# Parts of two projection units inside the end of the last head, and query units ahead of gate units, in a two-layer decoder step on 8 cores

## The chip, the cores and the metric

The kernel runs on the 8 cores of one Trainium2 chip (two dies, cores 0 to 3 and 4 to 7). Every core runs the same program on its own 64 prompt tokens, on the 192-token window and the history ahead of them, and on one sample sequence of 4 tokens. No core talks to another. The metric is the device time of the slowest core, in microseconds (us).

## The reference

The model has two layers: one of gated linear attention (GLA, 4 heads of 256 key and 512 value columns), then one of windowed softmax attention (8 key/value heads, 32 query heads of 64 columns), which reads keys and values projected once from the output of layer one. Cut to what matters:

```
# layer one
h = rmsnorm(x, norm_a);  q, k, v, gate, glr = split(h @ w_in_a)       # 2048 -> 6160 columns
o, S = gla_recurrence(q, k, v, decay(glr), s0)                        # per head
x = x + (rmsnorm(o, onorm) * silu(gate)) @ w_out_a                    # 2048 x 2048
# shared keys and values
k_sh, v_sh = split(rmsnorm(x, norm_kv) @ w_kv)                        # 2048 x 1024
# layer two
h = rmsnorm(x, norm_b);  q, gate = split(h @ w_in_b)                  # 2048 x 4096
o = softmax_with_sink(q, k_sh, v_sh, window=128)
x = x + (o * silu(gate)) @ w_out_b                                    # 2048 x 2048
y = rmsnorm(x, norm_f)
```

The states S of layer one, for the prompt and for the sample sequences, are outputs too.

## The kernel before

All weights are cut into 60 **units** of 256 output columns (2 MB in float32), numbered in the order in which they are multiplied. Units 0 to 23 are layer one's inputs (per head q, k, gate, v, gate, v), 24 to 31 are `outa` (w_out_a), 32 to 35 keys and values, 36 to 51 layer two's inputs (`qb`, `gateb`, here mixed: q0 to q4, g0, q5, g1, q6, g2, q7, g3 to g7), 52 to 59 `outb`.

Every product is made from float16 halves. A unit's weights are scaled by a power of two, found from their sum of squares, and split into a high part and a low part. So each unit needs: its load (SyncE's queue, two halves of 1 MB); for units below 36 two squares on ScalarE (`stat(u)`, L897), a sum over partitions on TensorE (`total(u)`, L492) and a scale on VectorE (`scale(u)`); the high part (`high(u)` on ScalarE, L909, and for most units its first half on VectorE, L1309); the low part on VectorE (`split(u)`, L1313, two halves); then 96 matmuls on TensorE (high by high, high by low, low by high). The input is split likewise: for `outa` the gated head outputs `O` become `H_OA`, after one scale found from the sum of their squares (`og_total`, `og_scaled`).

Each engine runs a list written out by hand, and semaphores tie the lists together. `total(u + 1)` stands ahead of unit u's matmuls on TensorE, and `stat(u + 2)` stands in unit u on ScalarE. Three raw buffers and two more in freed memory hold loaded weights, and the loads stand on SyncE in one fixed order. After the load of unit 27 that order has `states_out(3)`, which waits for head 3's new prompt state (`s_new`) and sample state (`s0_new`), and only then come the loads of units 28 and on.

A head's end (`finish`) runs inside the next head's jobs: transposes, `history_state`, `outputs`, `output_norm`, `window_state`, `sample_state` on TensorE, in float32. Head 3, the last, has no next head: its end stands alone, between the last job of layer one and unit 24.

In layer two, one loop pass of VectorE for unit u makes the row maxima of a pending head, splits unit u + 1, gates a finished head's output, and normalises the probabilities. `SCORES_OF`, `PROBS_OF`, `OUT_OF`, `GATED_OF` say after which unit a head's scores, transposed probabilities, output and gating come. The sample sequence is head number 8 of that row; its output (`sample_out`, 18 products) stands ahead of unit 51. After the last gate, the gated outputs `OB` are squared, scaled and split before unit 52 can start.

Of the kernel before, what the change touches and what calls it, by code (L numbers as in the profile page):

```python
# [9 lines left out]
P = 128  # L10
DM = 2048
NK = DM // P
SEQ, META, DT = 512, 16, 4
# [10 lines left out]
LIVE = DT + WIN  # L24
# [52 lines left out]
SCORES_OF, PROBS_OF, OUT_OF, GATED_OF, _gated = {}, {}, {}, {}, []  # L77
for _g in range(KV + 1):
    _scores = (QB[_g] if _g < KV else QB[-1] + 1) + 1
    _out = max([_scores + 3] + _gated[_g - 2:_g - 1])  # L80
    SCORES_OF[_scores], PROBS_OF[_scores + 2], OUT_OF[_out] = _g, _g, _g
    if _g < KV:
        _gated.append(max(_out, GB[_g]) + 1)
        GATED_OF[_gated[-1]] = _g
# [54 lines left out]

HI_EXP = 0x7F800000  # L140
# [57 lines left out]
def build(nc, I, O_):  # L198
# [6 lines left out]
    with ctx:  # L205
# [17 lines left out]
        VC = sb("VC", [P, NVEC + 2 * KV + 1])  # L223
# [7 lines left out]
        OSUM = sb("OSUM", [P, 4])  # L231
        OG_SUMS = ((0, 2, 0), (2, 3, 1), (3, HEADS, 3))
# [84 lines left out]

        def vec(name, n, p0=0, p1=P):
            return VC[p0:p1, VEC[name] + n:VEC[name] + n + 1]

# [53 lines left out]
        x1_in, sq1_step, sq1_total, rs1_step = sem("x1_in"), sem("sq1_step"), sem("sq1_total"), sem("rs1_step")  # L374
        xo_ready, rs_own_ready = sem("xo_ready"), sem("rs_own_ready")
# [6 lines left out]
        p_ready, pt_done, pt_kept, pv_done, ob_gated = sem("p_ready"), sem("pt_done"), sem("pt_kept"), sem("pv_done"), sem("ob_gated")  # L382
        ob_sum, ob_total, ob_scaled, ob_hi, ob_ready = sem("ob_sum"), sem("ob_total"), sem("ob_scaled"), sem("ob_hi"), sem("ob_ready")
# [7 lines left out]
        def all_low(engine):  # L391

            engine.wait_ge(h_ready, NK - len(LOW_BY_DVE))
            engine.wait_ge(h_ready_dve, len(LOW_BY_DVE))

# [84 lines left out]
        def _(pe):  # L480
# [33 lines left out]
            def job(j):  # L514
# [3 lines left out]
                if j >= BANKS:  # L518
                    pe.wait_ge(*freed(j - BANKS))
# [5 lines left out]
                for k in range(NK):  # L525
                    if j == FIRST[u] and k in (0, NK // 2):
                        pe.wait_ge(w_ready, 2 * u + (2 if k else 1))
                    if j == FIRST[U_OUTA] and k % 4 == 0:
                        pe.wait_ge(oa_ready, k // 4 + 1)
# [6 lines left out]
                last.then_inc(proj_done, 1)  # L536

# [139 lines left out]
            def outputs(h):  # L677
# [5 lines left out]
                for pair in range(2):  # L683
                    for v in (2 * pair, 2 * pair + 1):
# [11 lines left out]
                    last.then_inc(o_done, 1)  # L696
# [24 lines left out]

            first_jobs(3)
            for h in range(HEADS):
                s = 0 if h else CT
                for u in range(6 * h, 6 * h + 6) if h else range(1, 6):
                    for j in unit_jobs(u):
# [7 lines left out]
                        if s in FILL_AT:  # L734
                            rows(h, FILL_AT[s])
                        s += 1
            for s in range(6):
                finish(HEADS - 1, s)


            pe.wait_ge(og_sum, len(OG_SUMS))
            pe.wait_ge(att_kept, NLEV * HEADS)
            for n, (_, _, c) in enumerate(OG_SUMS):
                last = mm(XP[1][:, 0:1], ones[:], OSUM[:, c:c + 1], start=(n == 0), stop=(n == len(OG_SUMS) - 1))
            last.then_inc(og_total, 1)
            for u in range(U_OUTA, U_KV):
                for j in unit_jobs(u):
                    job(j)
                    if j == FIRST[U_OUTA] + 1:
                        sample_state(HEADS - 1)  # L750
                    elif j == LAST[U_OUTA + 1]:
# [55 lines left out]
            def window_out(g):  # L807
                pe.wait_ge(pt_kept, 2 * g + 2)
                if g >= 2:
                    pe.wait_ge(ob_gated, g - 1)  # L810
# [24 lines left out]
            def sample_out():  # L835
                pe.wait_ge(pt_kept, 2 * KV + 2)
                pe.wait_ge(ob_gated, KV - 1)
                pe.wait_ge(vc_in, 16)
                for m in range(KV + 1):
# [6 lines left out]
                last.then_inc(pv_done, 1)  # L846


            for u in range(U_B, U_OUTB):
                if OUT_OF.get(u) == KV:  # L850
                    sample_out()
# [4 lines left out]
                for steps, window, sample in ((PROBS_OF, window_probs, sample_probs), (SCORES_OF, window_scores, sample_scores),  # L856
                                              (OUT_OF, window_out, sample_out)):
                    if u in steps:
                        if steps[u] < KV:
                            window(steps[u])  # L860
                        elif sample is not sample_out:
                            sample()

# [20 lines left out]
        def _(act):  # L884
# [117 lines left out]
            def unit_part(j):  # L1002
# [9 lines left out]
                if j == FIRST[u] and u + 1 < NU and u != U_KV:  # L1012
                    high(u + 1)
                if u == U_KV - 1:
# [104 lines left out]

            def finish(h, s):  # L1120
# [26 lines left out]
            def gated_squares(n):  # L1147
                a, b, c = OG_SUMS[n]
                act.wait_ge(og_ready, b)
                act.wait_ge(*((og_sum, n) if n else (w_stat, 2 * TURN[U_B + U_OUTA - 1] + 2)))  # L1150
                x = O[:, VT * a:VT * b, :].rearrange("p k t -> p (k t)")
                A(junk[:, 0:VT * (b - a) * LIVE], x, ACT.Square, accum_out=OSUM[:, c:c + 1]).then_inc(og_sum, 1)


            for s in range(5):
                finish(HEADS - 1, s)
                if s in (1, 2):
                    gated_squares(s - 1)
            gated_squares(2)
            act.wait_ge(proj_done, FIRST[U_OUTA])  # L1160
            act.wait_ge(og_scaled, 1)
# [617 lines left out]
```

## Time and profile before

| what | value |
|---|---|
| median of 3 runs | 903.76 us (900.06 to 912.5) |
| the profiled execution | 891.75 us, span of its slowest core (7) 889.8 us |
| spans of the 8 cores | 871.2 to 889.8 us |
| TensorE busy | 804.3 us, 90% |
| ScalarE busy | 592.9 us, 67% |
| VectorE busy | 538.8 us, 61% |

All times below are those of core 7 in the profiled execution, in us from the start of its span. The stages of core 7: layer one's heads to 571, head 3's end to 613, `outa` to about 692, keys and values to about 730, the query and gate units to about 843, `outb` and the last norm to the end. "Granted clock" is the share of TensorE's full clock that the chip let it have in a stretch: 1.00 is 2.4 GHz, 0.50 is 1.2 GHz.

### The profile page before, as it was taken

To read this page: it belongs to the slowest core of one execution; us is meant where nothing else is said; L and a number is where in the kernel's file an instruction comes from. 1 tells how busy PE (TensorE), PEld (TensorE's weight loads), DVE (VectorE), ACT (ScalarE), POOL (GpSimd) and SP (SyncE) were. 2 spreads that over 40 slices of the span, in tenths; PEclk is the share of its full clock that TensorE was granted. 3 is DMA by queue.
4 is the path that set the end of the run, shared out by engine and by line. 5 is a ranking of instruction groups with operands and counts; after the bars stand their busy time and mean duration, and the time that the engine had idled before them with its cause. 6 is when DMAs were issued, how large, how long until landed. Compare 5 with 4: busy or idle time off the path is not lost.

```text
span 889.8 us, 19108 instructions; the slowest of 8 cores (871.2 to 889.8 us)
## 1 busy us (share of the span) xinstructions
PE 804.3 (90%) x8129; PEld 661.3 (74%) x8129; DVE 538.8 (61%) x758; ACT 592.9 (67%) x907; POOL 175.5 (20%) x130
## 2 busy tenths in 40 slices
PE   3789899999989999999999999998998898988786
PEld 1347788977778877787977688665997897767675
DVE  4894746422838332856321858006998969999487
ACT  4667787736575846585845586714579669889395
POOL 0680311210203010211110111001798110000000
PEclk9999999997999999999996999966999899989689
DMA  9905768473377582488371378721897678999750
GB/s 273 339 23 189 261 230 267 160 236 80 120 264 265 196 285 75 159 286 266 144 278 61 121 259 299 248 105 46 258 355 240 248 260 280 338 335 335 277 191 27
DMA packets 29812, 193.11 MB, mean 217 GB/s; under 512 B 3308, under 2 KB 5484, under 8 KB 7680
## 3 DMA queue, kind: packets, MB, share of 16 engines
q1 hardware_dynamic: 29312, 190.19, 62.3%
q0 software_dynamic: 416, 1.70, 0.7%
q8 instruction: 64, 1.05, 0.5%
q14 instruction: 20, 0.16, 0.1%
HBM read 186.46 MB, written 5.93 MB: 216 GB/s over the span
## 4 chain that ended last, share of the span: by engine, by line
PE 58%; DVE 17%; issue 8%; DMA 8%; ACT 8%; SPq 1%; POOL 0%; DVEq 0%; ACTq 0%
PE PB L533 11%; PE PB L534 11%; PE PB L535 11%; DVE w_lo_t L1313 8%; DMA raw<-in_w 7%; ACT w_hi_t L909 2%; PE YP L674 2%; PE XP L644 2%; DVE AR L1335 2%; PE YP L692 2%; DMA AR<-in_xT 2%; ACT junk L897 2%; DVE w_hi_t L1309 1%; PE T L482 1%; PE PB L509 1%
## 5 line engine op out<-in xcount | busy, mean ns | idle before, releaser
L533 PE MATMUL PB<-H,w_hi_t 128*128 128x266 f16 (+1 forms) x1376 | 367.1, 267 | 6.1 <-ACT AR L957 2.9
L534 PE MATMUL PB<-H,w_hi_t 128*128 128x266 f16 (+1 forms) x1376 | 368.7, 268 | 0.0
L535 PE MATMUL PB<-H,w_lo_t 128*128 128x266 f16 (+1 forms) x1376 | 365.4, 266 | 0.0
L897 ACT ACTIVATE junk<-raw 128x2048 bf16<-128x2048 f32 x114 | 217.5, 1908 | 73.3 <-DMA raw<-in_w 70.3
L1313 DVE SCALAR_TENSOR_TENSOR w_lo_t<-raw,SCL,w_hi_t 128x2048 f16<-128x2048 f32 x66 | 155.2, 2389 | 6.1 <-ACT w_hi_t L909 5.0
L533 PEld LDWEIGHTS PB<-H,w_hi_t 128*128 128x128 f16 x1376 | 134.3, 98 | 27.5 <-issue 8.6
L535 PEld LDWEIGHTS PB<-H,w_lo_t 128*128 128x128 f16 x1376 | 136.1, 99 | 14.4
L534 PEld LDWEIGHTS PB<-H,w_hi_t 128*128 128x128 f16 x1376 | 134.6, 98 | 14.4
L1657 POOL TENSOR_SCALAR SCL<-SCL,XS 128x1 f32<-128x1 f32 x28 | 36.6, 1307 | 449.4 <-DVE SCL L1260 449.4
L509 PE MATMUL PB<-AR,w_hi_t 128*128 128x68 f16 x768 | 85.2, 202 | 12.3 <-DVE w_lo_t L1313 9.9
L909 ACT ACTIVATE w_hi_t<-raw,SCL 128x2048 f16<-128x2048 f32 x34 | 68.0, 2000 | 40.6 <-DVE SCL L1260 40.3
L509 PEld LDWEIGHTS PB<-AR,w_hi_t 128*128 128x128 f16 x768 | 77.0, 102 | 17.9 <-issue 9.5
L511 PE MATMUL PB<-AR,w_lo_t 128*128 128x68 f16 x768 | 84.8, 201 | 2.3 <-issue 2.3
L510 PE MATMUL PB<-AR,w_hi_t 128*128 128x68 f16 x768 | 85.0, 204 | 0.0
L1446 DVE TENSOR_TENSOR AR<-AR 128x784 f32<-128x784 f32 x4 | 3.9, 976 | 130.1 <-ACT AR L1118 130.1
L511 PEld LDWEIGHTS PB<-AR,w_lo_t 128*128 128x128 f16 x768 | 77.5, 104 | 2.3 <-issue 2.3
L510 PEld LDWEIGHTS PB<-AR,w_hi_t 128*128 128x128 f16 x768 | 77.4, 102 | 0.0
L1313 DVE SCALAR_TENSOR_TENSOR w_lo_t<-raw,EARLY_SCL,w_hi_t 128x2048 f16<-128x2048 f32 x30 | 69.7, 2348 | 5.8 <-ACT w_hi_t L909 5.6
L1659 POOL TENSOR_SCALAR SCL<-SCL 128x1 f32<-128x1 f32 x36 | 63.7, 1770 | 3.2
L909 ACT ACTIVATE w_hi_t<-raw,EARLY_SCL 128x2048 f16<-128x2048 f32 x30 | 58.7, 1994 | 2.4 <-issue 2.4
L1313 DVE SCALAR_TENSOR_TENSOR w_lo_t<-H,EARLY_SCL,w_hi_t 128x2048 f16<-128x2048 f32 x18 | 41.8, 2347 | 3.3 <-ACT w_hi_t L909 3.2
L1309 DVE TENSOR_SCALAR w_hi_t<-raw,SCL 128x2048 f16<-128x2048 f32 x32 | 42.7, 1335 | 1.6 <-DVE SCL L1260 0.5
(236 smaller groups left out, 1234.1 us busy)
## 6 DMA issues: line engine op xcount, KB each, us to landing
raw<-in_w SPq DMA_DIRECT2D x144, 1024.0 KB, 9.1
H<-in_w SPq DMA_DIRECT2D x24, 1024.0 KB, 9.3
AR<-in_xT SPq DMA_DIRECT2D x4, 1064.0 KB, 11.7
AR<-in_s SPq DMA_DIRECT2D x4, 512.0 KB, 6.4
out_state_prompt<-AR SPq DMA_DIRECT2D x4, 512.0 KB, 10.7
out_state_sample<-AR SPq DMA_DIRECT2D x4, 512.0 KB, 10.9
AR<-in_xT SPq DMA_DIRECT2D x1, 1568.0 KB, 7.9
CST<-in_consts SPq DMA_DIRECT2D x1, 940.0 KB, 22.5
```

What stands on the lines that cost most here:

```text
L509: mm(bank, w_high, high, start=(k == 0 and c == 0), stop=False, skip_group_check=True)
L510: mm(bank, w_high, low, start=False, stop=False, skip_group_check=True)
L511: last = mm(bank, w_low, high, start=False, stop=(k == NK - 1), skip_group_check=True)
L533: mm(bank, w_high, high, start=(k == 0), stop=False)
L534: mm(bank, w_high, low, start=False, stop=False)
L535: last = mm(bank, w_low, high, start=False, stop=(k == NK - 1))
L897: A(junk[:], x, ACT.Square, accum_out=sums).then_inc(w_stat, 1)
L909: A(w_hi_t[:, u % 2, ks, :], RAWS[SLOT[place]][:, ks, :], ACT.Copy, scale=scl(u, 0)).then_inc(w_hi, 1)
L1309: TS(w_hi_t[:, u % 2, ks, :], source[:, ks, :], scl(u, 0), None, ALU.mult).then_inc(w_hi_dve, 1)
L1313: STT(out=w_lo_t[:, u % 2, ks, :], in0=source[:, ks, :], scalar=scl(u, 0), in1=w_hi_t[:, u % 2, ks, :], op0=ALU.mult, op1=ALU.subtract).th ...
L1657: G.tensor_scalar(scl(u, 3), scl(u, 2), of, factor, ALU.mult, ALU.mult).then_inc(us_step, 1)
L1659: G.tensor_scalar(scl(u, 4), scl(u, 3), -1.0, None, ALU.mult).then_inc(us_ready, 1)
```

## The change

Two edits are made together.

**Head 3's end.** Units 24 and 25 are cut into quarters of 24 matmuls (`outa_part`), over 4 of the 16 input blocks each. Blocks 0 to 11 belong to heads 0 to 2, and blocks 12 to 15 to head 3. The scale of `O` no longer waits for head 3's output: its part is bounded from the gates alone (`gate_bounds`, four squares on ScalarE with the factor `BOUND`), and the total is made ahead of layer one's last job (`product_total`). So quarters 0 to 2 of both units can stand between the float32 steps of head 3's end. Unit 25 adds up in another bank (`bank_of`). Quarter 3 of both waits for head 3. The sums and splits of units 25 and 26 move into the end too, and `sample_state(3)` moves behind unit 26's first job.

**Layer two.** The order of units becomes q0 to q7, then g0 to g7. Since no gate is there yet, a head's output is copied (`window_take`, `sample_take`) and multiplied later, seven heads at once (`gate_outputs(0, 7)`) and the last one alone. `sample_out` is cut in three, behind units 48, 49 and 50.

```diff
-AHEAD = 4
-for _g in range(KV + AHEAD):
-    UNITS += [("qb", _g)] if _g < KV else []
-    UNITS += [("gateb", _g - AHEAD)] if _g >= AHEAD else []
+UNITS += [("qb", g) for g in range(KV)] + [("gateb", g) for g in range(KV)]
...
+            def outa_part(u, quarter):
+
+                if quarter == 0:
+                    if u == U_OUTA:
+                        for c in range(CT):
+                            pe.wait_ge(*freed(FIRST[u] + c - BANKS))
+                    else:
+                        pe.wait_ge(att_kept, NLEV * HEADS)
+                if quarter % 2 == 0:
+                    pe.wait_ge(w_ready, 2 * u + (2 if quarter else 1))
+                pe.wait_ge(oa_ready, quarter + 1)
+                for k in range(4 * quarter, 4 * quarter + 4):
...
-            for s in range(6):
-                finish(HEADS - 1, s)
...
+            rows(head, NF - 2)
+            rows(head, NF - 1)
+            outa_part(U_OUTA, 0)
+            history_state(head)
+            outa_part(U_OUTA, 1)
+            outputs(head, ((0,),))
+            outa_part(U_OUTA, 2)
+            outputs(head, ((1,),))
+            outa_part(U_OUTA + 1, 0)
+            outputs(head, ((2, 3),))
+            outa_part(U_OUTA + 1, 1)
+            output_norm(head)
+            window_state(head)
+            pe.wait_ge(og_scale_step, 1)
+            total(U_OUTA + 2)
+            outa_part(U_OUTA + 1, 2)
+            outa_part(U_OUTA, 3)
+            outa_part(U_OUTA + 1, 3)
+            for u in range(U_OUTA + 2, U_KV):
                 for j in unit_jobs(u):
                     job(j)
-                    if j == FIRST[U_OUTA] + 1:
+                    if j == FIRST[U_OUTA + 2]:
                         sample_state(HEADS - 1)
...
+            finish(HEADS - 1, 0)
+            for c in range(3):
+                product_low(c)
+            split(U_OUTA + 1)
+            scale(U_OUTA + 2)
+            split(U_OUTA + 2, (0,))
+            output_gate(HEADS - 1)
+            product_low(3)
+            window_state(HEADS - 1)
...
-                window_gate(KV - 2)
...
-                    sample_gate(0, KV - 1)
+                    sample_take()
+                    gate_outputs(0, KV - 1)
```

On VectorE, at head 3's end, the program before has (`TENSOR_TENSOR` at L1446 and the rows of L1451 are head 3's output gate, `OG` is the scale of `O`, `H` the split input, `w_hi_t` at L1309 begins unit 25's split):

```order
L1446 TENSOR_TENSOR AR<-AR 128x784 [waits o_sq,on_step]
L1451 SCALAR_TENSOR_TENSOR O<-AR,VC,O 128x196 [waits bank_free0,og_step]
...
L1257 TENSOR_SCALAR OG<-XP 128x1 [waits og_total]
...
L1501 SCALAR_TENSOR_TENSOR H<-O,OG,H 128x4x196 [waits og_hi] x4
L1257 TENSOR_SCALAR SCL<-SP_ 128x1 [waits w_total,x1_in]
...
L1309 TENSOR_SCALAR w_hi_t<-raw,SCL 128x2048 [waits proj_done,w_step]
```

The changed program has at the same place (L1540 is the output gate, L1346 on `SCL` and the second L1401 are unit 26's scale and split):

```order
L1590 SCALAR_TENSOR_TENSOR H<-O,OG,H 128x4x196 [waits og_hi] x3
L1401 TENSOR_SCALAR w_hi_t<-raw,SCL 128x2048 [waits proj_done]
...
L1346 TENSOR_SCALAR SCL<-SP_ 128x1 [waits w_total]
...
L1401 TENSOR_SCALAR w_hi_t<-raw,SCL 128x2048 [waits outa_half,w_step]
L1405 SCALAR_TENSOR_TENSOR w_lo_t<-raw,SCL,w_hi_t 128x2048 [waits w_hi_dve]
L1540 TENSOR_TENSOR AR<-AR 128x784 [waits o_sq,on_step]
...
L1590 SCALAR_TENSOR_TENSOR H<-O,OG,H 128x4x196 [waits og_hi]
```

Head 3's output gate, and with it the fourth quarter of `H`, moved behind unit 26's scale and the first half of its split.

On TensorE, from the end of head 3's work to unit 26's first job, the changed program has (L743 is `window_state`, L503 `total`, L564 the quarters, L542 an ordinary job, L749 `sample_state`):

```order
L743 MATMUL YP<-AR 128x512 [waits o_kept]
...
L503 MATMUL SP_<-WSUM,ones 128x1 [waits w_step,w_stat,og_scale_step]
...
L564 MATMUL PB<-H,w_hi_t 128x196 [waits oa_ready]
...
L503 MATMUL SP_<-WSUM,ones 128x1 [waits w_step,w_stat]
...
L542 MATMUL PB<-H,w_hi_t 128x196 [waits w_ready,bank_free0]
...
L749 MATMUL YP<-AR 128x512 [waits s_new]
```

Unit 26's `total` stands behind `window_state`, and `sample_state` now stands behind unit 27's `total` and unit 26's first job.

On TensorE, at the end of layer two's input units, the program before has (L482 transposes the sample's probabilities, L815 and L816 are head 7's output, L844 and L845 `sample_out`, L509 unit 51):

```order
L482 MATMUL T<-CST,AR 128x128 [waits pt_kept,p_ready]
L482 MATMUL T<-CST,AR 4x128
L815 MATMUL YP<-AR 64x128 [waits ob_gated,pt_kept]
L816 MATMUL YP<-AR 64x128
...
L844 MATMUL YP<-AR 64x8 [waits vc_in,ob_gated,pt_kept]
L845 MATMUL YP<-AR 64x8
L844 MATMUL YP<-AR 128x16
...
L509 MATMUL PB<-AR,w_hi_t 128x68 [waits w_ready,bank_free1]
```

The changed program has from unit 48 on (L520 is a unit, L902 the sample's output, L926 the sum behind unit 51):

```order
L902 MATMUL YP<-AR 64x8 [waits vc_in,ob_taken,pt_kept]
...
L520 MATMUL PB<-AR,w_hi_t 128x68 [waits w_ready,bank_free1]
...
L520 MATMUL PB<-AR,w_hi_t 128x68 [waits w_ready,bank_free0]
...
L520 MATMUL PB<-AR,w_hi_t 128x68 [waits w_ready,bank_free1]
...
L926 MATMUL XP<-OSUM,ones 128x1 [waits ob_sum]
```

The sample's output begins three units earlier, and nothing but unit 51 itself stands between unit 50's last third of it and the sum.

## Rows read from the trace of the kernel before

**Rows 1.** Busy time by engine in a stretch: us, each engine, PEclk, DMA share, GB/s

```profile
570.00:610.00 40.00, 36.36 (x117) 22.63 (x116) 2.98 (x8) 9.13 (x23) 2.90 (x5) 0.67 0.43 145
```

**Rows 2.** Timeline of TensorE at head 3's end: start, us, what [idle before it]

```profile
574.76 5.43 PE L674 MATMUL YP<-AR 128*128 128x512 f32 x12 [0.35 <-ACT AR L1090]
...
601.00 2.07 PE L707 MATMUL YP<-AR 64*128 64x512 f32 x2
...
613.04 0.32 PE L533 MATMUL PB<-H,w_hi_t 128*128 128x196 f16 x1 [2.83 <-DVE H L1501]
```

**Rows 3.** The chain that ended last, at head 1's end: start, us, what

```profile
332.13 0.85 PE YP L692 x4
334.57 0.85 PE YP L692 x4
...
347.87 1.33 PE T L701 x8
354.65 1.05 PE YP L707 x2
```

**Rows 4.** Busy time by engine in two stretches, PEclk the third from the end

```profile
468.00:481.00 13.00, 13.00 (x45) 8.73 (x44) 0.00 (x0) 5.39 (x9) 0.00 (x0) 0.50 0.00 1
584.00:617.00 33.00, 28.74 (x88) 19.39 (x89) 8.00 (x17) 7.94 (x13) 3.38 (x7) 0.50 0.10 32
```

**Rows 5.** Timeline of VectorE at head 3's end and unit 24

```profile
601.96 0.98 DVE L1446 TENSOR_TENSOR AR<-AR 128x784 f32<-128x784 f32 x1 [29.35 <-ACT AR L1118]
602.97 1.42 DVE L1451 SCALAR_TENSOR_TENSOR O<-AR,VC,O 128x196 f32<-128x196 f32 x4
...
616.09 1.29 DVE L1309 TENSOR_SCALAR w_hi_t<-raw,SCL 128x2048 f16<-128x2048 f32 x1
617.41 4.62 DVE L1313 SCALAR_TENSOR_TENSOR w_lo_t<-raw,SCL,w_hi_t 128x2048 f16<-128x2048 f32 x2
```

**Rows 6.** Timeline of ScalarE in unit 24

```profile
610.88 3.47 ACT L1164 ACTIVATE H<-O,OG 128x784 f16<-128x784 f32 x4 [5.50 <-DVE OG L1496]
616.09 2.00 ACT L909 ACTIVATE w_hi_t<-raw,SCL 128x2048 f16<-128x2048 f32 x1 [1.74 <-DVE SCL L1260]
617.99 1.90 ACT L897 ACTIVATE junk<-raw 128x2048 bf16<-128x2048 f32 x1
```

**Rows 7.** Timeline of SyncE's queue, around head 3's states

```profile
626.52 0.34 SPq L441 DMA_DIRECT2D out_state_sample<-AR  x1
626.90 7.35 SPq L434 DMA_DIRECT2D raw<-in_w  x6
```

**Rows 8.** The two loads issued from 626.5 to 628.4 (unit 28), issue to landing

```profile
L434 SPq DMA_DIRECT2D raw<-in_w x2: 459/748/1037, 626.9 to 628.0; - x2
DMA to landing us min/median/max: 7.8/8.9/10.1
```

**Rows 9.** Timeline of TensorE, the totals ahead of units 26 and 27

```profile
634.02 0.19 PE L492 MATMUL SP_<-WSUM,ones 128*128 128x1 bf16 x2
642.21 0.19 PE L492 MATMUL SP_<-WSUM,ones 128*128 128x1 bf16 x2
```

**Rows 10.** Timeline of VectorE in layer two, three splits

```profile
757.47 4.62 DVE L1313 SCALAR_TENSOR_TENSOR w_lo_t<-H,EARLY_SCL,w_hi_t 128x2048 f16<-128x2048 f32 x2
764.04 4.61 DVE L1313 SCALAR_TENSOR_TENSOR w_lo_t<-raw,EARLY_SCL,w_hi_t 128x2048 f16<-128x2048 f32 x2
...
825.26 2.34 DVE L1313 SCALAR_TENSOR_TENSOR w_lo_t<-raw,EARLY_SCL,w_hi_t 128x2048 f16<-128x2048 f32 x1
```

**Rows 11.** Timeline of TensorE in layer two, transposes of two heads' probabilities

```profile
766.09 0.60 PE L482 MATMUL T<-CST,AR 128*64 128x128 f32 x4
772.41 0.60 PE L482 MATMUL T<-CST,AR 128*64 128x128 f32 x4
```

**Rows 12.** Timeline of TensorE ahead of unit 51

```profile
825.44 0.25 PE L844 MATMUL YP<-AR 128*64 128x8 f32 x2 [1.40 <-issue]
```

**Rows 13.** Timeline of VectorE at the end of layer two's input units

```profile
834.05 0.44 DVE L1608 TENSOR_TENSOR O<-YP,O 64x56 f32<-64x56 f32 x2 [6.45 <-PE YP L845]
...
842.85 0.16 DVE L1257 TENSOR_SCALAR OG<-XP 128x1 int32<-128x1 int32 x1 [1.14 <-PE XP L867]
```

More of the change, by code:

```diff
@@ L536, in job @@
                 last.then_inc(proj_done, 1)
+            def outa_part(u, quarter):
[9 more added lines that the diff above has]
+                for k in range(4 * quarter, 4 * quarter + 4):
+                    high, low = operands(u, k, 0, LIVE)
+                    for c in range(CT):
+                        bank, first = bank_of(FIRST[u] + c), k == 0 and (u == U_OUTA or c == 0)
+                        w_high = w_hi_t[:, u % 2, k, c * P:(c + 1) * P]
+                        w_low = w_lo_t[:, u % 2, k, c * P:(c + 1) * P]
+                        mm(bank, w_high, high, start=first, stop=False, skip_group_check=True)
+                        mm(bank, w_high, low, start=False, stop=False, skip_group_check=True)
+                        last = mm(bank, w_low, high, start=False, stop=(k == NK - 1), skip_group_check=True)
+                        if k == NK - 1:
+                            last.then_inc(proj_done, 1)
+                if (u, quarter) == (U_OUTA, 1):
+                    last.then_inc(outa_half, 1)
             def first_keys():
@@ L675, in history_state, with outputs @@
                     last.then_inc(hist_done, 1)
-            def outputs(h):
+            def outputs(h, pairs=((0, 1), (2, 3))):
                 pe.wait_ge(s_kept, KT * h + KT)
@@ L682, in outputs @@
                 pe.wait_ge(s0_in, 16 * (h + 1))
-                for pair in range(2):
-                    for v in (2 * pair, 2 * pair + 1):
+                for vs in pairs:
+                    for v in vs:
+                        pair = v // 2
                         base, cols = (v % 2) * LIVE, slice(v * P, (v + 1) * P)
@@ L860, in _ @@
                             window(steps[u])
-                        elif sample is not sample_out:
+                        else:
                             sample()
+                if u in OUT_OF:
+                    window_out(OUT_OF[u])
+                if u in SAMPLE_OUT_OF:
+                    sample_out(SAMPLE_OUT_OF[u])
             pe.wait_ge(ob_sum, 2)
@@ L1146, in _, with product_high @@
                         rows_keep(h, FILL_AT[s])
[L1147 to L1161, printed above, removed]
-            for c in range(4):
+                    if h == HEADS - 1 and s in (12, 13):
+                        gated_squares(s - 12)
+                    if h == HEADS - 1 and s == 15:
+                        gate_bounds()
+            def product_high(c):
+                if c == 0:
+                    act.wait_ge(proj_done, FIRST[U_OUTA])
+                    act.wait_ge(og_scaled, 1)
                 ks = slice(4 * c, 4 * c + 4)
                 A(H_OA[0][:, ks, :], O[:, ks, :], ACT.Copy, scale=OG[:, 1:2]).then_inc(og_hi, 1)
+            head = HEADS - 1
+            rows_keep(head, NF - 2)
+            product_high(0)
+            rows_keep(head, NF - 1)
+            product_high(1)
+            product_high(2)
+            high(U_OUTA + 1)
+            state_keep(head)
+            stat(U_OUTA + 2)
+            output_square(head)
+            output_factor(head)
+            act.wait_ge(og_ready, HEADS)
+            product_high(3)
             for j in range(FIRST[U_OUTA], FIRST[U_KV]):
@@ L1356, in unit_part @@
                 kind, n = UNITS[u]
-                if j == FIRST[u] and u < U_B and u != U_KV:
+                if j == FIRST[U_OUTA + 1]:
+                    split(U_OUTA + 2, (1,))
+                elif j == FIRST[u] and u < U_B and u not in (U_OUTA, U_KV):
                     next_unit(j)
@@ L1670, in _ @@
                 product_factor(u)
+            for u in range(U_OUTA, U_OUTA + 3):
+                product_factor(u)
             pool.wait_ge(og_ready, HEADS)
```

165 lines of the change are left out of this document (98 added, 67 removed).

## The prediction

> **What bounds the kernel now.** I read the stretches by stage first, then in each stage the wait that ends last. Head 3's end is 40 us long, TensorE is busy in 36.4 of them, and its mean granted clock is 0.67 [rows 1]. So what can be won there is less idle time than clock: from 584 to 617 the clock stands at 0.50 while TensorE is busy in 28.7 of 33 us [rows 4]. Behind it, in `outa`, TensorE is full and a unit takes 8.2 us from one total to the next [rows 9]. In layer two's input units VectorE is the bound: splits follow each other at 6.57 us where one takes 4.61 and the rest is the heads' small work [rows 10]. This stage ends badly: unit 52's first half is split at 825.26, then VectorE waits 6.45 us for the sample's output on TensorE [rows 12, 13], and only at 842.85 does it know the scale of the gated outputs [rows 13], 17.6 us later. `outb` behind it is again VectorE's, and neither edit touches it.
>
> The sum is made against the profiled execution: 891.75 us, 2 us above its span of 889.8. The median of the runs is 903.76, 12.0 us more. I carry the difference over as it is.
>
> **Term 1, head 3's end.** The tempting sum is: the end takes as long as before, two units (16.4 us) lie in it, so up to 12 us are won. What decides is when unit 27 may start, because its `total(28)` needs unit 28's squares, these need its load, and the load stands behind `states_out(3)` in SyncE's fixed order. In the program before, the sample state leaves at 626.52, unit 28's load is issued at 626.90 [rows 7] and its second half lands 10.1 us after its issue at 628.0 [rows 8], at 638.1. One square of 1.9 us [rows 6], and unit 27's start at 642.21 [rows 9] is free with some 2 us to spare. So I follow `s0_new` through the changed program.
>
> Start. The total and the product total now stand ahead of layer one's last job. No row shows this: at least nothing, at most about the 1.33 of the output norm's sum [rows 3] and a hop of 0.35 [rows 2]; I take 1.7, as VectorE must answer in between. The first quarter then waits for a high part of 0.87 (3.47 for four) [rows 6] and a low part of about 0.98 (the pass of the same 784 columns) [rows 5], of which the transposes hide some; 1.1 is left. Where history began at 574.76 [rows 2], the first quarter starts at 577.5.
>
> TensorE up to `total(26)`, at full clock: five quarters at 8.2 / 4 = 2.05, so 10.2; history 5.4 [rows 2]; four outputs at 2.44 (from 332.13 to 334.57); norm 1.33; `window_state` 4 pairs of 1.05 [rows 3]. Together 30.9: `total(26)` at 608.4.
>
> VectorE and ScalarE then, all on the path, since head 3's gate stands behind unit 26's scale and half split: scale 0.4, high half 1.29, low half 2.3, gate 0.98 + 1.42 [rows 5], high quarter 0.87 [rows 6], low quarter 0.98: 8.2. The last quarters can start at 616.6. TensorE has by then only quarter 2 of unit 25 to do and idles some 6 us.
>
> Then: quarter 3 of unit 24, which I take at half clock after that idle time, 4.1; `high(26)`, which waits for it, 2.0; both squares of unit 27 at 1.9 and a read of 0.2, 4.2 [rows 6]; `total(27)`; unit 26's first job, half of 8.2, and 1.2 for a slow start; and `sample_state` with its two updates, which I put at 2.8. That is 4.1 + 2.0 + 4.2 + 0.2 + 5.3 + 2.8 = 18.6: the sample state leaves at 635.2, where it left at 626.52. In the program before it did not have to pass unit 27's squares nor a job of unit 26.
>
> So unit 28's load is 8.7 us later. Of this the spare 2 us come back, and up to 2 more, as the prompt state is long gone and no longer shares the engines with it: between +4.7 and +6.7, I take +5. TensorE stands idle for about 10 us ahead of unit 27 and begins it at half clock: +2. From there on units are TensorE's at 8.2 again, and a delay is carried to the end. At full clock in the head's end: **+7**, between +4 and +9.
>
> The clock. Head 2's end, between full jobs, had 13 us at 0.50, head 3's 33 [rows 4]. Quarters between the float32 steps make something in between or better. I take 10 us at half clock in the 31 us path, which costs 5; the bounds are nothing, and all of it as in the second of rows 4, 33 / 2 = 17. **Term 1 is +12**, between +4 and +26.
>
> Here a page speaks of the same thing. Rows 4 show TensorE busy in 28.74 of 33 us, and all of 13 us, at clock 0.50. The Trainium skill, TensorE: Matmul & The Clock Gate, "What's actually happening", says that "activity releases the throttle" and gives the busy engine 2.4 GHz. By that rule the end would run at full clock and this part would be 0, so term 1 would be +7; the trace does not agree for float32 passes of few columns, whose busy time did not hold the clock.
>
> Other parts of this edit cost nothing. ScalarE's two squares of `O` leave the end and stand with `gate_bounds` in head 3's last jobs, about 5 us; what hides them is TensorE's own work on the last jobs. GpSimd's factors of units 24 to 26 come earlier. Without that cover layer one's last job would come up to 2 us later.
>
> **Term 2, layer two.** Up to unit 40 the order is the same. In a pass, VectorE does one split and one head's steps, 6.57 us [rows 10]; with a copy of a head's output 6.8. Before, query passes alternate with shorter gate passes; now they come first. The same instructions add up to the same time, so unit 52's first half would be split at 825.3 as before. TensorE's full pass (job, transposes, scores, output) is 6.3 us, the distance of two transposes with all of it between them [rows 11]: under 6.8, but not by much. I charge 1.5 us for it and for ScalarE, whose gate chains now meet the last heads' exponentials. Bounds: a gain of 1, as VectorE's few waits may go, and a loss of 4.
>
> From there: half split 2.3, the sample's copies 0.44 (the same form at 834.05 [rows 13]), seven heads' product 1.2 (952 columns at the rate of 784 in 0.98 [rows 5]), half split 2.3, gate 0.35, last product 0.3, and 1.2 to the scale, as between the last gate and 842.85, 1.14 of it idle [rows 13]: 8.1. Before 17.6. Gain 9.5, less the 1.5: **term 2 is -8**, between -10.5 and -5.5. What hides the sample's 18 products is VectorE's pass: a third of them, some 1.5 us at full clock, fits beside a gate unit. The loads keep up, as a late buffer is not what stops this stage in any row I read.
>
> **Sum.** +12 - 8 = +4: 895.75 us for the profiled execution, and 903.76 + 4, about **907**, for the median.
>
> **The rivals.**
>
> A. The clock holds in head 3's end and the load is quick: term 1 is +4, term 2 is -10. For it: quarters of dense float16 work stand every 2 to 5 us. Against it: rows 4. Gives 903.76 - 6 = 898.
>
> B. The end's gain arrives: units 28 and on wait for no load, since something lets the state out earlier than I count. Unit 27 would start when unit 26 ends, about 637 instead of 642.21, so -5, and -8: 891. Against it: `sample_state` stands behind unit 26's first job in the order, and SyncE's order is unchanged.
>
> C. The clock falls and stays at half through the whole end, as in the second of rows 4: +12 more, 920. For it: it happened there on this very work.
>
> D. Slower: TensorE becomes the bound in the query units. At half clock its full pass is up to twice 6.3 us, 12.6, against VectorE's 6.8. The point from which it decides is a mean pass above 6.8, which needs half clock for about a tenth of the time. Kept low for five full passes (units 40 to 44), with TensorE 10.8 as not all of it is array time: 5 x 4 = 20 more, 927. For it: at head 2's end it fell even between full jobs [rows 4]. Against it: a fuller TensorE should hold it better than before, and a short fall is absorbed by the 0.5 us a pass to spare.
>
> E. The changed order does not do what it says: `sample_out` still ends late because its inputs do. ScalarE copies the sample's probabilities behind unit 48's high part; if one more unit passes, VectorE waits at `sample_take`, and term 2 shrinks by up to 5: 912. It lies within the forecast's range.
>
> **How the numbers follow.** Forecast with E (900 to 914): 0.45. A: 0.25. C: 0.12. B: 0.10. D: 0.08. The predicted time is the forecast's, 907. Leaving out D and the lower half of B, and the outermost of C, the range is 892 to 922. A measurement of this kernel tells 2% from no change, here 885.7 and 921.8. Below it lies only a part of B with the best of term 2: 0.04. Above it D and a part of C: 0.12. Within: 0.84.
>
> **What would show each step.** In the profile of the changed kernel: the sample state's output on SyncE's queue later than 626.5, at about 635 or later; TensorE idle ahead of unit 27 for `stat(28)` with a landing just before it; idle time of TensorE ahead of unit 24's last quarter, released by VectorE; a clock between 0.5 and 1 from 585 to 610; splits at about 6.8 us in the query units and 5 to 5.4 in the gate units; about 8 us from the first half split of unit 52 to the scale. The prediction is wrong if unit 27 starts before 642, if the clock stays low in layer two, or if the wait for the sample's output is still there.

## The result, and the profile after

The changed kernel takes 909.0 us (median of 21 runs), the kernel before 904.0 in the same comparison: ratio 1.0071, 95% interval 1.0047 to 1.0095. By this ratio it is 6.4 us slower, where +4 was forecast; the ratio compares only executions in which no die was in its slow state, so it isn't the quotient of the two medians.

The profiled execution of the changed kernel took 909.26 us; its slowest core, 6, has a span of 907.3. That core was already late when the changed part began (its total of unit 24 at 556.3, core 7 of before 544.0), so two spans say little here. I read core 7 again and measure every step from the core's own `total(24)`: 544.0 before, 540.5 after.

Core 7 of the changed kernel, busy time by engine in the stretches of [rows 1] and [rows 4] and two more (columns as there):

```profile
570.00:610.00 40.00, 37.13 (x244) 27.65 (x242) 10.42 (x13) 13.76 (x23) 0.62 (x1) 0.91 0.26 93
584.00:617.00 33.00, 26.89 (x197) 20.79 (x196) 6.96 (x11) 8.05 (x12) 4.94 (x5) 0.96 0.00 1
575.00:609.00 34.00, 33.53 (x210) 24.94 (x211) 8.19 (x7) 10.67 (x15) 0.00 (x0) 0.92 0.25 93
617.00:636.00 19.00, 14.45 (x108) 12.26 (x109) 6.70 (x10) 5.90 (x5) 1.89 (x4) 0.79 0.23 83
```

The clock of 0.50 in [rows 4] is gone: 0.96 in the same stretch, with TensorE less busy than before. The time was lost elsewhere, and TensorE's waits from 600 to 660 say where (who waited, at which line, for whom; total us, times, longest):

```profile
PE SP_ L503 <- ACT junk L957: 11.3, 2, 7.2
PE PB L564 <- DVE H L1590: 6.6, 1, 6.6
```

L503 is a total, L564 a quarter. The second is the last quarters' wait for head 3's gate. VectorE's timeline, against [rows 5], has the scale and half split of unit 26 in front of it:

```profile
608.88 0.16 DVE L1346 TENSOR_SCALAR SCL<-SP_ 128x1 int32<-128x1 int32 x1 [25.77 <-PE SP_ L503]
...
609.32 1.29 DVE L1401 TENSOR_SCALAR w_hi_t<-raw,SCL 128x2048 f16<-128x2048 f32 x1
610.65 2.35 DVE L1405 SCALAR_TENSOR_TENSOR w_lo_t<-raw,SCL,w_hi_t 128x2048 f16<-128x2048 f32 x1
612.91 0.97 DVE L1540 TENSOR_TENSOR AR<-AR 128x784 f32<-128x784 f32 x1
613.92 1.42 DVE L1545 SCALAR_TENSOR_TENSOR O<-AR,VC,O 128x196 f32<-128x196 f32 x4
616.36 1.04 DVE L1590 SCALAR_TENSOR_TENSOR H<-O,OG,H 128x784 f16<-128x784 f32 x1 [1.02 <-ACT H L1239]
```

The first is two totals that wait for squares: 4.1 us at unit 27, 7.2 at unit 28. For unit 28 the chain goes through SyncE's queue (against [rows 7]; L450 and L452 are the two state outputs), then the load, then ScalarE:

```profile
618.74 0.34 SPq L450 DMA_DIRECT2D out_state_prompt<-AR  x1
636.39 0.34 SPq L452 DMA_DIRECT2D out_state_sample<-AR  x1
636.77 3.47 SPq L445 DMA_DIRECT2D raw<-in_w  x6
```

```profile
636.72 2.00 ACT L969 ACTIVATE w_hi_t<-H,SCL 128x2048 f16<-128x2048 f32 x1 [9.07 <-DVE SCL L1349]
642.60 1.91 ACT L957 ACTIVATE junk<-raw 128x2048 bf16<-128x2048 f32 x1 [3.88 <-DMA raw<-in_w]
...
645.04 1.91 ACT L957 ACTIVATE junk<-raw 128x2048 bf16<-128x2048 f32 x1 [0.43 <-DMA raw<-in_w]
```

And the totals ahead of units 26 and 27, against [rows 9]:

```profile
627.70 0.20 PE L503 MATMUL SP_<-WSUM,ones 128*128 128x1 bf16 x2 [4.10 <-ACT junk L957]
647.09 0.21 PE L503 MATMUL SP_<-WSUM,ones 128*128 128x1 bf16 x2 [7.16 <-ACT junk L957]
```

At the end of layer two's input units VectorE no longer waits for the sample's output; from the half split at 833.58 to the scale it takes 8.5 us, against 17.6 in [rows 10, 13]:

```profile
833.58 2.35 DVE L1405 SCALAR_TENSOR_TENSOR w_lo_t<-raw,EARLY_SCL,w_hi_t 128x2048 f16<-128x2048 f32 x1
835.85 0.47 DVE L1709 COPY AR<-YP 64x64 f32<-64x64 f32 x2
836.35 1.15 DVE L1717 TENSOR_TENSOR O<-O,AR 128x952 f32<-128x952 f32 x1
837.41 2.35 DVE L1405 SCALAR_TENSOR_TENSOR w_lo_t<-raw,EARLY_SCL,w_hi_t 128x2048 f16<-128x2048 f32 x1
...
842.10 0.16 DVE L1346 TENSOR_SCALAR OG<-XP 128x1 int32<-128x1 int32 x1 [1.54 <-PE XP L927]
```

### The profile page after: what moved, and what is told of

Same layout as the page of the kernel before. It is cut to its first block, busy times and chain, and to the rows that moved or that the text cites. A ratio compares the mean times of both kernels' runs of the same rounds, so it can differ in the third digit from the quotient of the medians.

```text
span 907.3 us, 19137 instructions; the slowest of 8 cores (876.2 to 907.3 us)
## 1 busy us (share of the span) xinstructions
PE 798.4 (88%) x8135; PEld 658.8 (73%) x8135; DVE 538.0 (59%) x757; ACT 592.6 (65%) x913; POOL 176.0 (19%) x130
## 4 chain that ended last, share of the span: by engine, by line
PE 47%; DVE 17%; DMA 17%; issue 10%; ACT 6%; SPq 1%; POOL 0%; DVEq 0%; ACTq 0%
DMA raw<-in_w 12%; DVE w_lo_t L1405 10%; PE PB L542 9%; PE PB L543 9%; PE PB L544 9%; DMA out_state_sample<-AR 3%; PE YP L708 2%; ACT junk L957 2%; DVE AR L1427 2%; DMA AR<-in_xT 2%; PE YP L727 2%; PE XP L678 1%; PE XP L652 1%; PE YP L728 1%; ACT w_hi_t L969 1%
## 5 line engine op out<-in xcount | busy, mean ns | idle before, releaser
L542 PE MATMUL PB<-H,w_hi_t 128*128 128x266 f16 (+1 forms) x1312 | 354.0, 270 | 5.4 <-ACT AR L1017 5.4
L543 PE MATMUL PB<-H,w_hi_t 128*128 128x266 f16 (+1 forms) x1312 | 355.1, 271 | 0.0
L544 PE MATMUL PB<-H,w_lo_t 128*128 128x266 f16 (+1 forms) x1312 | 352.5, 269 | 0.0
L542 PEld LDWEIGHTS PB<-H,w_hi_t 128*128 128x128 f16 x1312 | 129.4, 99 | 27.9 <-issue 6.5
L544 PEld LDWEIGHTS PB<-H,w_lo_t 128*128 128x128 f16 x1312 | 130.8, 100 | 14.5
L543 PEld LDWEIGHTS PB<-H,w_hi_t 128*128 128x128 f16 x1312 | 129.6, 99 | 14.4
L1762 POOL TENSOR_SCALAR SCL<-SCL,XS 128x1 f32<-128x1 f32 x28 | 38.8, 1385 | 457.4 <-DVE SCL L1349 457.4
L520 PE MATMUL PB<-AR,w_hi_t 128*128 128x68 f16 x768 | 82.9, 199 | 12.6 <-DVE w_lo_t L1405 10.1
L520 PEld LDWEIGHTS PB<-AR,w_hi_t 128*128 128x128 f16 x768 | 75.8, 100 | 17.3 <-issue 8.7
L521 PE MATMUL PB<-AR,w_hi_t 128*128 128x68 f16 x768 | 82.7, 201 | 0.2 <-issue 0.2
L522 PE MATMUL PB<-AR,w_lo_t 128*128 128x68 f16 x768 | 82.5, 198 | 0.0
L521 PEld LDWEIGHTS PB<-AR,w_hi_t 128*128 128x128 f16 x768 | 76.1, 101 | 0.0
L1764 POOL TENSOR_SCALAR SCL<-SCL 128x1 f32<-128x1 f32 x36 | 71.9, 1996 | 3.2
L1540 DVE TENSOR_TENSOR AR<-AR 128x784 f32<-128x784 f32 x4 | 3.9, 974 | 102.2 <-ACT AR L1180 102.2
L1506 DVE TENSOR_TENSOR AR<-AR 128x384 f32<-128x384 f32 (+2 forms) x32 | 17.3, 539 | 43.2 <-PE XP L678 35.3
## 6 DMA issues: line engine op xcount, KB each, us to landing
out_state_sample<-AR SPq DMA_DIRECT2D x4, 512.0 KB, 11.8
```

The lines of the kernel that those rows point to most:

```text
L520: mm(bank, w_high, high, start=(k == 0 and c == 0), stop=False, skip_group_check=True)
L521: mm(bank, w_high, low, start=False, stop=False, skip_group_check=True)
L522: last = mm(bank, w_low, high, start=False, stop=(k == NK - 1), skip_group_check=True)
L542: mm(bank, w_high, high, start=(k == 0), stop=False)
L543: mm(bank, w_high, low, start=False, stop=False)
L544: last = mm(bank, w_low, high, start=False, stop=(k == NK - 1))
```

## The experiments

Single cores differ by more than the effects, so I reduce each profiled execution to a few marks, each as its distance from the same core's `total(24)`, and take the median of the eight cores. The row "before" is in us, the others are differences from it. "Half split 52" is VectorE's first low half of unit 52, "scale" that of the gated outputs. The last column is the measured ratio times 904 less 904. Kernels whose instructions are the same up to unit 35 still differ at the marks up to there (layer two alone and before by up to 1.4 us, both repairs with the new and with the old layer two by up to 1.8), so a difference under 2 us between single marks says little.

| kernel | total 27 | state out | total 28 | total 29 | total 35 | half split 52 | scale | end | timed |
|---|---|---|---|---|---|---|---|---|---|
| before | 88.6 | 81.0 | 96.8 | 105.1 | 167.7 | 279.5 | 296.0 | 342.8 | |
| changed | -2.5 | +13.8 | +10.1 | +12.1 | +13.6 | +15.3 | +7.4 | +7.1 | +6.4 |
| end alone | -2.9 | +13.5 | +9.9 | +11.4 | +10.8 | +11.5 | +10.7 | +10.2 | +10.6 |
| layer two alone | +1.4 | +0.8 | +1.4 | +1.2 | +1.0 | +2.6 | -5.4 | -5.2 | -9.5 |
| states later | -4.2 | +12.1 | +2.7 | +5.3 | +5.1 | +7.3 | -0.9 | +0.2 | -1.2 |
| gate first | -11.4 | +4.6 | +0.5 | +2.0 | +1.2 | +2.9 | -5.3 | -4.7 | -2.6 |
| both repairs | -11.6 | +4.8 | -4.6 | -2.0 | -2.5 | -1.2 | -9.2 | -8.7 | -6.4 |
| fill | -4.6 | +10.1 | +0.6 | +3.9 | +3.8 | +4.5 | -3.4 | -3.7 | |
| squares earlier | -15.6 | +0.6 | -11.9 | -8.0 | -8.6 | -7.9 | -15.9 | -15.5 | -13.7 |
| split first | -15.7 | +4.4 | -11.2 | -11.3 | -11.8 | -11.6 | -19.5 | -19.2 | -17.9 |
| layer two, states later | +1.0 | +9.2 | +1.0 | +0.9 | +0.5 | +1.8 | -6.2 | -5.7 | -7.1 |
| both repairs, old layer two | -11.5 | +5.7 | -3.7 | -0.5 | -0.7 | -1.4 | -1.4 | -1.3 | -1.1 |
| sample in one block | -2.8 | +13.6 | +9.3 | +11.1 | +10.7 | +10.9 | +6.6 | +6.4 | +11.5 |

**Each edit alone.** One kernel has all hunks of head 3's end and the old order of units in layer two, the other only those of layer two:

```diff
 # end alone
+            outa_part(U_OUTA, 0)
+            history_state(head)
...
 # layer two alone
+UNITS += [("qb", g) for g in range(KV)] + [("gateb", g) for g in range(KV)]
+SAMPLE_OUT_OF = {U_OUTB - 4: (0, 1, 2), U_OUTB - 3: (3, 4, 5), U_OUTB - 2: (6, 7, 8)}
```

> The edit of head 3's end alone; layer two keeps its old order. If the prediction's first term is right as a whole (the state leaves late, so the load of unit 28 is late, and part of the path is at half clock), this kernel is 12 us slower than before: ratio 1.013, 1.010 to 1.016. From the trace of the changed kernel, where the start of unit 35 came 13.6 us later, measured from the total of unit 24, the upper half of that is the likelier. If instead the two edits disturb each other (a later stage pays for the first edit's order), this one alone costs under 8 us: ratio below 1.009.

> The edit of layer two alone; head 3's end as before. By the prediction's second term it is 8 us faster: ratio 0.991, 0.989 to 0.994. The stretch from unit 52's first half split to the scale of the gated outputs should shrink from 17.6 us to about 8, and the split itself should come 0 to 2 us later. Rival: the sample's output is late for its inputs, VectorE waits for it at its copies, and only 2 to 4 us are won (0.996 to 0.998).

Measured: 1.0117 (1.0058 to 1.0175) and 0.9895 (0.9825 to 0.9964). Their product is 1.0011, which the widths of the two intervals let stand beside 1.0071. The marks are sharper: +10.2 and -5.2 us give +5.0, against +7.1 for both in the profiled execution. Of the missing 2.1, 1.5 us were lost between units 29 and 35 of the changed kernel's execution alone, at a clock told of in the last section. What is left is within the scatter of the marks, so no run shows the edits to disturb each other.

**The state outputs behind three loads.** The changed kernel with one number in SyncE's order altered:

```diff
-                elif u == U_OUTA + RAW:
+                elif u == U_OUTA + RAW + 3:
                     states_out(HEADS - 1)
```

> The changed kernel, but SyncE issues head 3's two state outputs behind the loads of units 28, 29 and 30 and not ahead of them. If the state in SyncE's order is what holds unit 27, then unit 27's start comes 6 to 8 us earlier against the total of unit 24 (about 100 us behind it, not 107) and the kernel falls to between 5 us below and 1 us above the kernel before: ratio 1.000 (0.995 to 1.002). If it is the clock and the longer path through the end that cost the time, the load is no longer waited for but unit 27 starts within 2 us of where it did: ratio 1.005 to 1.009.

Measured 0.9987 (0.9949 to 1.0025). Unit 28's total comes 7.4 us earlier. TensorE's waits from 600 to 665 (core 0) show what is left:

```profile
PE SP_ L503 <- ACT junk L957: 6.8, 2, 4.0
PE PB L564 <- DVE H L1590: 6.6, 1, 6.6
```

No load is among the causes now; ScalarE's squares and VectorE's gate remain. So of the 12.1 us at unit 29's total, 6.8 were the load chain's and 5.3 the path's through the end.

**The gate first.**

```diff
-            scale(U_OUTA + 2)
-            split(U_OUTA + 2, (0,))
             output_gate(HEADS - 1)
             product_low(3)
+            scale(U_OUTA + 2)
+            split(U_OUTA + 2, (0,))
             window_state(HEADS - 1)
```

> The changed kernel, but VectorE takes head 3's output gate and the last low quarter ahead of unit 26's scale and first half split. By the prediction 4 us of VectorE work then leave the path to TensorE's last quarters; the sample state leaves 3 to 4 us earlier, and with it unit 28's load and all behind: ratio to the kernel before about 1.003 (1.001 to 1.005), where the changed kernel had 1.007. If VectorE's order is not on the path (TensorE waits there for the norm's factor or for its own steps), the ratio stays at 1.006 to 1.009.

Measured 0.9971 (0.9930 to 1.0012): more than expected. The state leaves 9.2 us earlier than in the changed kernel (94.8 to 85.6), not 3 to 4. I had counted only the 4 us of work that move. But the gate also stopped waiting for unit 26's total: on core 7 it begins 62.2 us behind `total(24)`, 10.2 us earlier than in the changed kernel (72.4), and the whole 6.6 us of idle time ahead of the last quarters went; there the last quarters ran at full clock. The gate on VectorE, core 7:

```profile
601.70 0.97 DVE L1540 TENSOR_TENSOR AR<-AR 128x784 f32<-128x784 f32 x1 [21.21 <-ACT AR L1180]
```

Ahead of its totals TensorE now waits only for squares, 9.6 us of it at unit 28's, where the load still stands behind the states:

```profile
PE SP_ L503 <- ACT junk L957: 13.7, 2, 9.6
```

**Both repairs, and controls.**

> The changed kernel with both repairs: the state outputs issued behind the loads of units 28 to 30, and the output gate ahead of unit 26's scale. With the states alone later, unit 28's total came 15.1 us behind unit 27's; with the gate alone first, unit 27's total came at 77.3 us behind unit 24's. If both act separately, unit 28's total comes at 77.3 + 15.1 = 92.4, which is 4.4 us earlier than in the kernel before, and with layer two's gain of some 5 to 8 us the kernel is 10 to 12 us faster than before: ratio 0.987 to 0.990. If one hides the other (the load was the last wait in both), it stays where the gate alone had it: 0.996 to 0.998.

> Layer two's edit with head 3's end as before, and the state outputs issued behind the loads of units 28 to 30. The prediction said that in the kernel before the state in SyncE's order leaves 2 us to spare, so that this changes nothing: ratio as that of layer two's edit alone, 0.989 to 0.992 by its run, with unit 28's total within 1 us. If the state held the kernel before as well, unit 28's total comes 3 us or more earlier.

> Head 3's end with both repairs, layer two in its old order. If the two edits are independent, it stands to the edit of the end alone as the kernel with both repairs stands to the changed kernel: unit 35's total 2 to 3 us earlier than in the kernel before and not 11 later, ratio 0.997 (0.994 to 1.000). If layer two's new order gave back what an earlier end wins, the gain here is 3 us or more larger.

With both repairs 0.9929 (0.9899 to 0.9960), and unit 28's total at 92.2, the 92.4 of the expectation. The ratio is less than the 0.987 to 0.990 expected, though its interval reaches 0.990; the marks (-8.7 us) say 0.990. Layer two's edit with the states later, on the old end: 0.9922 (0.9875 to 0.9968), with unit 28's total at +1.0 beside +1.4. So before the change the state in SyncE's order cost nothing; the edit of the end made it the last wait. Both repairs with the old layer two: 0.9988 (0.9953 to 1.0023), unit 35's total at -0.7, where -2 to -3 was expected, beside -2.5; up to there the two programs are the same, so this is scatter. From unit 35's total to the end the old layer two takes 0.6 us less than in the kernel before (-1.3 beside -0.7), the new one 6.2 less (-8.7 beside -2.5). The end's gain is not given back in layer two.

**Filling the idle time.** In the kernel with the states later, products that nobody reads:

```diff
+            def fill(n):
+                for m in range(n):
+                    mm(XP[1][:, 0:LIVE], w_hi_t[:, 1, m % 8, 0:P], H_OA[0][:, m % 4, :], start=True, stop=True)
...
+            fill(60)
             outa_part(U_OUTA, 3)
             outa_part(U_OUTA + 1, 3)
+            fill(38)
```

> The kernel with the states issued later, and 60 float16 products of 128 x 176 whose result nobody reads in TensorE's idle 6.6 us ahead of unit 24's last quarter, 38 more in its idle 4.0 us ahead of unit 27's total (0.087 us each at full clock: 5.2 and 3.3 us). If TensorE's idle time is what halves the clock behind it, the last quarters and units 26 and 27 run at full clock and unit 29's total comes 3 to 5 us earlier than without them (105 to 107 us behind unit 24's, not 110.4). If the clock falls for what the end does as a whole, the mean stays, and the products themselves delay the last quarters by 0 to 5 us.

The same 22 us of both kernels (core 0), from about unit 26's total on: first with the products, then without (the third number from the end is the clock):

```profile
612.00:634.00 22.00, 19.58 (x220) 18.47 (x218) 12.20 (x17) 6.85 (x6) 6.50 (x7) 1.00 0.36 115
```

```profile
617.70:639.70 22.00, 11.47 (x99) 10.54 (x98) 12.53 (x18) 6.84 (x6) 6.50 (x7) 0.80 0.26 76
```

The clock stands at 1.00 and not 0.80 (from its own unit 26's total on, every core has 1.00 with the products and 0.77 to 0.80 without), and unit 28's total comes 2.1 us earlier, although TensorE does 8 us more work. In the trace the products are 128 x 196, not 176, and take the 0.087 us each that was expected. Unit 29's comes only 1.4 earlier, at 109.0 and so outside the expected 105 to 107: 2.8 us of unfilled idle time stood ahead of unit 28's total, and the half clock came there. Its few runs gave no ratio.

**The sample's output in one block.**

```diff
-SAMPLE_OUT_OF = {U_OUTB - 4: (0, 1, 2), U_OUTB - 3: (3, 4, 5), U_OUTB - 2: (6, 7, 8)}
+SAMPLE_OUT_OF = {U_OUTB - 2: tuple(range(KV + 1))}
```

> The changed kernel, but all 18 products of the sample's output stand behind unit 50 in one block and not in thirds behind units 48 to 50. The prediction had a third of them, 1.5 us, fit beside a gate unit. All of them are about 4.6 us at full clock: if they no longer fit, VectorE waits for them at its copies or for unit 50's end, and the scale of the gated outputs comes 2 to 4 us later (ratio to the kernel before 1.009 to 1.011 where the changed kernel has 1.007). If TensorE had that time free anyway, nothing changes.

Measured 1.0127 (1.0060 to 1.0194), an interval that also holds the changed kernel's 1.0071, so the times alone show no loss. From the half split to the scale it takes 12.8 us in the median of the cores, not 8.5. VectorE's waits (core 7, 815 to 865) and the copies:

```profile
DVE AR L1709 <- PE YP L903: 3.1, 1, 3.1
DVE O L1435 <- ACT tmp L1028: 2.7, 1, 2.7
```

```profile
840.91 0.47 DVE L1709 COPY AR<-YP 64x64 f32<-64x64 f32 x2 [3.10 <-PE YP L903]
```

So 4.3 of the 7.5 us won at this place hang on the thirds: TensorE's products first, and behind them unit 51's gate. Not all of it is lost to the kernel: the half split itself comes earlier, and from unit 35's total to the scale the single block costs 2.1 us more than the thirds (+6.6 less +10.7 against +7.4 less +13.6), the lower end of the 2 to 4 expected.

**Squares and split earlier.** Two further versions, to see whether the next waits named are real. The first stands on both repairs, the second on the first:

```diff
             stat(U_OUTA + 2)
+            stat(U_OUTA + 3)
             output_square(head)
...
-                elif j < FIRST[u] + 2 and u + 2 < U_B and u != U_KV:
+                elif u == U_OUTA + 1:
+                    stat(u + 3, (j - FIRST[u],))
+                elif j < FIRST[u] + 2 and u + 2 < U_B and u not in (U_OUTA + 2, U_KV):
...
 # split first, in VectorE's loop over outa
-                if j == LAST[U_OUTA + 1]:
+                if j == FIRST[U_OUTA + 2]:
                     sample_state(HEADS - 1)
```

> The kernel with both repairs, and ScalarE's squares of unit 27 ahead of head 3's output copies, where ScalarE waits 4.5 and 6.4 us for TensorE, and those of unit 28 in unit 25's jobs in place of unit 26's. TensorE's idle 4.1 us ahead of unit 27's total and 2.8 us ahead of unit 28's both stood behind such squares. If they are the last wait there, unit 27's total comes 4 us and unit 28's 5 to 7 us earlier than with the two repairs (92.2 to 85.5 or 87.5 us behind unit 24's), and the kernel is 13 to 16 us faster than before: ratio 0.982 to 0.986. If the splits of VectorE behind the sample state are as late as the squares, 2 us or less are won: 0.991.

> The kernel with the earlier squares, and unit 27's scale and split on VectorE ahead of the sample state's two updates and not behind them. VectorE waited there 2.7 us for the state's products on TensorE, with the split queued behind it, and TensorE stood idle 3.6 us in unit 27 for a bank that VectorE emptied late. If that order is the last wait, unit 29's total comes 3 us earlier (94 and not 97.1 us behind unit 24's) and the kernel is 2 to 4 us faster than without it: ratio to the kernel before 0.980 to 0.983. If TensorE is full otherwise, the gain is under 1 us: 0.984 to 0.986.

Measured 0.9848 (0.9795 to 0.9902) and 0.9802 (0.9759 to 0.9845). In the first, unit 27's total came 4.0 us earlier than with both repairs, as expected, and unit 28's 7.3, at 84.9 (85.5 to 87.5 expected); in the second unit 29's total came at 93.8, where 94 was expected and the first had 97.1. TensorE's waits on core 7, 600 to 665, in the one:

```profile
PE PB L542 <- DVE AR L1471: 4.9, 3, 3.6
```

and in the other:

```profile
PE PB L542 <- DVE AR L1471: 1.4, 2, 0.8
```

The last version beats both kernels: 2.0% faster than before, by its interval 1.6 to 2.4%. In its end the clock doesn't fall on core 7:

```profile
565.00:635.00 70.00, 65.43 (x585) 54.71 (x584) 45.75 (x56) 37.66 (x42) 26.91 (x26) 1.00 0.71 234
```

## Why the prediction was right or wrong, point by point

**Sign, size and range** held: +4 forecast, +6.4 measured, 907 against 909.0, inside 892 to 922. Within 2% held too. (903.76 + 4 is 907.8; the forecast wrote 907.) One of its two terms missed, and the sum came nearer than that term did, which is told below.

**Term 1 (+12)** was right in its path. On core 7, from its `total(24)`, with the prediction's positions less 544.0 in brackets:

- first quarter 35.0 (33.5);
- `total(26)` 68.1 (64.4, or 69.4 with the 5 us booked for the clock);
- last quarters 76.9 (77.6 with them);
- sample state out 95.9 (96.2 with them).

Over all cores unit 28's total came 10.1 us later (5 for the load and 5 for the clock were booked) and unit 29's 12.1. On core 7 alone unit 35's total came 12.0 us later, 1.4 of it between units 29 and 35. Alone the edit cost 10.6 timed and 10.2 by the marks, so over all cores the 12 was 1.4 to 1.8 too much. TensorE's idle time was 6.6 us ahead of the last quarters, where some 6 were named, and 7.2 ahead of unit 27, where about 10 were. The two causes were then taken apart: moving the states took 7.4 us off, and with the gate first as well unit 35 starts 2.5 us earlier than before the change.

Inside it, **one size was off in the clock.** I had 10 us at half clock in the path up to the last quarters. On core 7, 5.0 us of it stood behind the first quarter, so 2.5 us and not 5; the later start (+1.5) hid that. By [rows 4] I expected the float32 steps to bring the clock down even between quarters. With float16 work woven in, the same stretch had 0.96.

The fill showed that TensorE kept busy with float16 products held 1.00 where the same stretch with idle time had 0.80. The Trainium skill, TensorE: Matmul & The Clock Gate, "What's actually happening", says that "activity releases the throttle"; the trace of the changed kernel agrees (33.53 of 34 us busy at 0.92), and the one of before, 28.74 of 33 us busy at 0.50 [rows 4], does not. The prediction put that down to float32 passes of few columns. No run shows this: the passes of that stretch write 1 to 512 columns, and the last 4 us of the 13 at 0.50 [rows 4] are float16 work of a full job.

**The 2 us that "come back"** were nearer 3: before, the load's second half landed 4.7 us ahead of unit 28's total (92.1 to 96.8), after it 2.0 (104.9 to 106.9). The faster landing gave 1 us more: 11.1 us from the sample's output to the landing before, 10.1 after. Together they gave 3.7 us, as much as the prediction's step from 8.7 to +5.

**Term 2 (-8) is the step that failed**, in its size. It was too large by some 1.5 to 3 us. The gain from unit 52's half split to the scale was put at 9.5, from 17.6 to 8.1. Core 7 did just that (17.6 to 8.5), but it was the worst of the eight cores before: their median is 16.0, and the gain 7.5. The 1.5 charged for the query passes was about right: +1.7 from unit 35's total to the half split in the changed kernel, +1.6 in layer two's edit alone, most of it between the splits of units 41 and 44 (19.2 us before, 20.4 after). And from the scale to the end both kernels take 0.6 to 0.7 us more than before (47.2 and 47.3, not 46.6), which I had at nothing. The ten profiled kernels with the new order take 46.7 to 47.3 there, the three with the old one 46.5 to 46.7; the cause stays open. These three medians add up to -5.1. Term 2 by the marks, from unit 35's total to the end, is -6.5 in the changed kernel and -6.2 alone; taken on each core first, the medians are -6.2 and -4.8. Alone it timed -9.5, with an interval from -16 to -3 that cannot tell these apart.

**The sum** was helped by luck. Alone, by the marks, the terms are +10.2 and -5.2 where +12 and -8 were booked: both too large, with opposite signs, so that +4 stands beside +5.0.

**The rivals.** A (clock holds, quick load): the clock nearly held, but the load was late, and it was the load that decided. B (the gain arrives, unit 27 at -5): refuted as it stood, and instructive. With the states moved out of the way unit 27's start was still at +2.7, since the load covered two more waits, the gate behind the split and the squares. With the gate first as well it came to -4.6, where B has -5, and with the squares earlier too to -11.9. C and D (a clock that stays down in the end or in layer two) did not come; in layer two the changed kernel has 10.9 us at 0.50 a core between unit 35's total and the scale, the one before 21.7. E (the sample waits on): VectorE had no such wait.

**The conditions named** came out as written: state out later than 635 on core 7 (636.39), TensorE idle ahead of unit 27 just after a landing, idle ahead of the last quarters released by VectorE. The three query passes from unit 41's split on took 20.4 us on core 7, 6.8 each, as said. The last five gate passes there took 4.8 to 6.7, on average 5.4 (one of them, from the split at 823.80 to that at 828.63, 4.8), where 5 to 5.4 were named.

## What to carry to other kernels

A transfer that waits inside a fixed queue is harmless only as long as its state is early: whoever makes the state later must look at what is queued behind it. Before counting work moved into a gap as won, follow each engine to the first step that the next stage needs, and put nothing ahead of that step that is needed later; one number in a queue's order and one swap in VectorE's were worth 13 us here, and the next two waits named by the trace 11 more. Size a wait from all cores, not from the slowest alone.

## What the runs showed of the hardware

In the profiled execution of the changed kernel six of the eight cores have stretches with a granted clock of 0.81, neither 1.00 nor 0.50. Core 7, with TensorE busy throughout:

```profile
672.00:685.00 13.00, 13.00 (x135) 13.00 (x134) 9.20 (x13) 8.76 (x9) 9.86 (x10) 0.81 0.69 214
```

Cores share them in pairs (2 with 3, 4 with 5, 6 with 7), from unit 28 on to within half a microsecond of each core's own time, 30 to 84 us a core in all; cores 0 and 1 have none. No other profiled execution of this study has any. Between the totals of units 29 and 35 the six cores take 63.8 to 65.7 us, cores 0 and 1 61.6 and 62.1, and the cores of the kernel before 62.1 to 62.8. That is most of why unit 35's total is at +13.6 in the changed kernel and +10.8 with the end's edit alone. What sets them off was not found.

In head 3's end the half clock came with idle time of TensorE: on core 7 of the changed kernel 6.6, 4.1 and 7.2 us of idle time were ended or followed by 0.50 for 3 to 10 us each. In the last version, whose idle pieces there are 1.7 us and less, core 7 had none from 565 to 635, core 0 one of 6.8 us, behind its 1.7. Idle time isn't the whole of it: in the kernel before, core 7's clock also fell to 0.50 at 467.5 us, inside TensorE's unbroken work ([rows 4] show the stretch).
